# Squared ReLU of a decoder layer's MLP: which engine squares each tile for its rounded high part and its low rest, and from where

## The edit

ScalarE now makes the high part of a tile by its own Square of `relu`, directly behind the relu of the same tile, where it copied VectorE's square of the tile before. VectorE squares by a scalar_tensor_tensor, (bank max 0) times `relu`, so that one operand comes from the bank, and makes the low part of the same tile at once; it waits for `mid_hi` and for its own square. Since VectorE now reads the bank too, TensorE waits for `sq_ready` in place of `relu_done` before it writes a bank again. The tail of ScalarE's `mid_high(7)` behind the last relu is gone, since each tile has its own.

```diff
@@ relu_tile / mid_high, ScalarE
             def mid_high(n, c):
-                act.wait_ge(sq_ready, 8 * c + n + 1)
-                act.activation(mid[:, n, HI, :], sq[:, n % 2, :], ACT.Copy).then_inc(mid_hi, 1)
+                act.wait_ge(relu_done, 8 * c + n + 1)
+                act.activation(mid[:, n, HI, :], relu[:, n % 2, :], ACT.Square).then_inc(mid_hi, 1)
@@ mlp_step, ScalarE
                         relu_tile(n, c)
-                        if n > 0:
-                            mid_high(n - 1, c)
-                        if n == 7:
-                            mid_high(n, c)
+                        mid_high(n, c)
@@ mlp_step, VectorE
-                for n in range(9):
-                    if n < 8:
-                        dve.wait_ge(relu_done, 8 * c + n + 1)
-                        if n > 1:
-                            dve.wait_ge(mid_ready, 8 * c + n - 1)
-                        dve.tensor_tensor(sq[:, n % 2, :], relu[:, n % 2, :], relu[:, n % 2, :],
-                                          ALU.mult).then_inc(sq_ready, 1)
-                    if n > 0:
-                        dve.wait_ge(mid_hi, 8 * c + n)
-                        dve.tensor_tensor(mid[:, n - 1, LO, :], sq[:, (n - 1) % 2, :],
-                                          mid[:, n - 1, HI, :].bitcast(F32), ALU.subtract).then_inc(mid_ready, 1)
+                for n in range(8):
+                    a, j = divmod(n, 4)
+                    dve.wait_ge(relu_done, 8 * c + n + 1)
+                    if n > 1:
+                        dve.wait_ge(mid_ready, 8 * c + n - 1)
+                    dve.scalar_tensor_tensor(sq[:, n % 2, :], (pa if a else pj)[:, j, :], 0.0, relu[:, n % 2, :],
+                                             ALU.max, ALU.mult).then_inc(sq_ready, 1)
+                    dve.wait_ge(mid_hi, 8 * c + n + 1)
+                    dve.wait_ge(sq_ready, 8 * c + n + 1)
+                    dve.tensor_tensor(mid[:, n, LO, :], sq[:, n % 2, :], mid[:, n, HI, :].bitcast(F32),
+                                      ALU.subtract).then_inc(mid_ready, 1)
@@ second_first, TensorE
-                            pe.wait_ge(relu_done, j + 1 + 8 * c)
+                            pe.wait_ge(sq_ready, j + 1 + 8 * c)
@@ mlp_step, TensorE
-                            pe.wait_ge(relu_done, 4 * v + j + 1 + 8 * c)
+                            pe.wait_ge(sq_ready, 4 * v + j + 1 + 8 * c)
```

## The computation

```python
D_MODEL = 2048
SEQ = 512
D_FF = 4 * D_MODEL
...
    x = x + gate1[:, None, :] * mix

    h = _modulate(_rms_norm(x, norm2_g), shift2, scale2)
    y = jnp.square(jax.nn.relu(h @ w_mlp1)) @ w_mlp2
    return x + gate2[:, None, :] * y
```

## Baseline

| what | value |
|---|---|
| median of 3 runs | 2438.81 us (2431.74, 2439.72, 2438.81) |
| the profiled execution's own time | 2437.39 us |
| its span | 2435.6 us |
| TensorE (PE) busy | 97% of the span |
| VectorE (DVE), ScalarE (ACT), GpSimd (POOL) busy | 41%, 26%, 40% |
| granted TensorE clock, mean | 0.987 of full speed |

### One profiled run, no edit

How to read it: one execution, slowest core, us unless ns; L and a number is a source line. 1 busy time by engine, 2 the same in 40 slices (tenths; PEclk the granted TensorE clock), 3 DMA queues, 4 the chain that set the end, 5 groups by cost and what they waited for, 6 DMA issues and landing times.

```text
span 2435.6 us, 26802 instructions
## 1 busy us (share of the span) xinstructions
PE 2374.5 (97%) x10878; PEld 1926.7 (79%) x10878; DVE 990.3 (41%) x1365; ACT 640.1 (26%) x894; POOL 973.3 (40%) x414
## 2 busy tenths in 40 slices
PE   6999998999999999899999999999999999999999
PEld 4687687788878887788888888888888888888887
DVE  2237899877744777732022031131121221221121
ACT  4222332223223221232122232222221221221232
POOL 1233243234433334354444444444444444444442
PEclk8999999999999999999999999999999999999999
DMA  9975465667833532222333223322323223322331
GB/s 355 347 277 198 149 214 191 211 226 271 289 109 104 207 122 83 91 90 83 104 104 101 81 96 104 105 95 79 105 104 101 80 97 104 105 88 85 104 125 49
DMA packets 183695, 342.89 MB, mean 141 GB/s; under 512 B 4337, under 2 KB 31124, under 8 KB 182804
## 3 DMA queue, kind: packets, MB, share of 16 engines
q1 hardware_dynamic: 174944, 336.77, 40.4%
q10 hardware_dynamic: 8628, 4.28, 0.6%
HBM read 324.26 MB, written 16.78 MB: 140 GB/s over the span
## 4 chain that ended last, share of the span: by engine, by line
PE 87%; DVE 8%; DMA 3%; issue 1%; ACT 1%; SPq 0%; POOL 0%; ACTq 0%; DVEq 0%
PE pj L1189 51%; PE pa L1189 30%; DVE part_rows L1008 1%; DVE score L933 1%; DVE m L932 1%; DMA ada_first<-w_ada_in 1%; PE pa L1193 1%; PE pa L1261 1%; DVE sq L1165 1%; PE pa L1380 1%; DMA raw<-w_in_in 1%; DVE ada_acc L1008 1%; DMA resid<-xT_dram 1%; PE pa L1414 1%; PE pa L1437 1%
## 5 line engine op out<-in xcount | busy, mean ns | idle before, releaser
L733 POOL TENSOR_TENSOR w_lo<-raw,w_hi 128x1024 fp32r<-128x1024 f32 (+1 forms) x396 | 954.8, 2413 | 1400.1 <-ACT w_hi L501 1400.1
L501 ACT ACTIVATE w_hi<-raw 128x1024 fp32r<-128x1024 f32 (+1 forms) x396 | 416.1, 1054 | 1533.4 <-PE pj L1189 993.0
L1189 PE MATMUL pj<-h,w_hi 128*128 128x512 f32 x1664 | 520.9, 394 | 4.0 <-DVE h L828 2.5
L1189 PE MATMUL pj<-w_hi,h 128*128 128x512 f32 (+1 forms) x1536 | 482.1, 391 | 16.1 <-DVE rot L960 9.6
L1189 PEld LDWEIGHTS pj<-h,w_hi 128*128 128x128 f32 x1664 | 312.3, 190 | 76.3 <-issue 11.2
L1165 DVE TENSOR_TENSOR sq<-relu 128x512 f32<-128x512 f32 x64 | 160.5, 2508 | 517.0 <-ACT relu L689 517.0
L1189 PEld LDWEIGHTS pj<-w_hi,h 128*128 128x128 f32 x1536 | 287.6, 190 | 88.2 <-issue 24.8
L1189 PE MATMUL pa<-h,w_hi 128*128 128x512 f32 x1152 | 357.2, 391 | 0.0
L1189 PE MATMUL pj<-h,w_lo 128*128 128x512 f32 x832 | 326.0, 392 | 0.0
L1189 PE MATMUL pj<-mid,w_hi 128*128 128x512 f32 x1024 | 316.7, 390 | 5.6 <-DVE mid L1169 5.6
L1189 PE MATMUL pa<-mid,w_hi 128*128 128x512 f32 x1024 | 316.0, 390 | 0.0
(11 more groups left out here) (167 smaller groups left out, 1690.9 us busy)
## 6 DMA issues: line engine op xcount, KB each, us to landing
raw<-w_mlp_in SPq DMA_DIRECT2D x64, 2048.0 KB, 8.8
ada_rows<-w_ada_in SPq DMA_DIRECT2D x64, 1024.0 KB, 5.1
raw<-w_in_in SPq DMA_DIRECT2D x22, 2048.0 KB, 10.1
ada_first<-w_ada_in SPq DMA_DIRECT2D x32, 1024.0 KB, 9.8
raw<-w_out_in SPq DMA_DIRECT2D x8, 2048.0 KB, 8.0
ret<-ret_dram SPq DMA_DIRECT2D x32, 256.0 KB, 3.8
raw<-w_in_in SPq DMA_DIRECT2D x4, 1792.0 KB, 14.6
x_nat<-x_in SPq DMA_DIRECT2D x4, 1024.0 KB, 9.7
```

What stands on the lines that cost most here:

```text
L501: act.activation(split_chunk(w_hi, u, j), raw_chunk(u, j), ACT.Copy).then_inc(hi_done, 1)
L733: pool.tensor_tensor(split_chunk(w_lo, u, j), raw_chunk(u, j), split_chunk(w_hi, u, j).bitcast(F32), ALU.subtract).then_inc(lo_done, 1)
L1189: last = pe.matmul(dst, lhs[a], rhs[b], start=start and n == 0, stop=stop and n == 2)
```

## Timing with the edit

About level: a run takes 0.26% less time than it did.

| | before | changed |
|---|---|---|
| median | 2435.6 us (19 runs, 2429.4 to 2444.5) | 2429.5 us (19 runs, 2424.6 to 2436.2) |
| profiled execution, span | 2435.6 us | 2429.2 us |

The ratio is 0.9974, with a 95% interval of 0.9965 to 0.9984: 0.26% faster; the medians differ by 6.1 us. The interval leaves out 1, so the gain is real.

A forecast was written before the change was run, and what follows sets the result against it. TensorE carries 87% of the chain of waits, so only its standing still can be won. Eight pauses of 0.98 us make 7.8 us: 2438.81 - 7.8 = 2431.0 us, range 2424 to 2437.

The forecast's parts named there:

- Where the time lay: TensorE's pause in the second product of each of eight MLP steps: 0.98 us each, 7.8 us in all, goes wholly.
- Why TensorE waited: In the second product, tile 6's low part stood behind tile 7's square, which GpSimd held to 2.51 us.
- Tile 6 and tile 7 each with 5.2 us to spare: Second product: tile 6 ready about 1107.7, wanted 1112.90; tile 7 ready about 1113.2, wanted 1118.34.
- The banks: Banks come free about 0.8 us later; `pa` 3 is written 23 chunks after its relu; TensorE's cost nothing.
- Sizes of the new instructions: MLP tiles: VectorE's square 0.75 us, ScalarE's Square 0.62 us, held low part up to 1.9 us.
- The rule on bank operands: VectorE's square: the skill page gives 65 ns more from a bank, the trace 4 ns; the sum does not change.
- Rival A: Tops of steps: longer waits for issue give back 4.9 us, leaving 2.9 us, so 2435.9 us; chance 0.08.
- Rival B: VectorE's square still held by GpSimd; tile ready at 1108.4, still 4.5 us early, 2431.0 us; chance 0.06.
- Rival C: TensorE's clock falls in the MLP without pauses; eight stretches cost 16.4 us, so 2447.4 us; chance 0.03.
- Rival D: ScalarE reloads its function table around each Square, 2.6 us per tile within idle time, 2431.0 us; chance 0.01.
- The size of the whole: Whole kernel: 7.8 us saved, 0.32% faster, median 2431.0 us; span 7 to 9 us shorter.
- The clock: TensorE in the MLP: granted clock stays 1.00; a slower one was weighed only from running without a pause.

The follow-up runs named there:

- e4: The changed kernel, with TensorE taking kk 0 to 7 of the first output tile in one go; ratio 0.9969 against the kernel before.
- e5: The kernel before with VectorE's order changed, and TensorE taking kk 0 to 7 of the first output tile in one go; ratio 1.0010.
- e1: The kernel before with the order alone changed: low part directly behind its own square, ScalarE copying that same tile; ratio 0.9961.
- e2: The kernel before with the square's operand from the bank alone, order and ScalarE's copy as before; ratio 0.9975.
- e3: The kernel before with ScalarE's Square of relu as the high part alone, VectorE's square and order as before; ratio 1.0002.
- e6: The changed kernel with one unused reciprocal of 3.35 us on VectorE ahead of the low part of tile 6; ratio 0.9972 against the kernel before.
- e7: The changed kernel with three unused reciprocals on VectorE ahead of the low part of tile 6; ratio 1.0189 against the kernel before.
- e8: The kernel before, with VectorE's square also waiting until GpSimd has finished its subtraction; ratio 1.0003.

## Afterwards

### Why the prediction was right, and where it was off

- **Where the time lay**: right. Eight pauses, gone. Of the 8.6 us saved behind the cut, 7.8 are the pauses. The other 0.8 is about what the tops of the steps gave, where the wait for issue fell from 2.0 to 1.0 us; that was not forecast, and I can't show it to be the change's work, since this wait is anywhere from nothing (e4) to 1.3 us (e5) in the traces of the experiments.
- **Why TensorE waited**: right, and the experiments say more. The prediction described the order and the held square side by side and did not say what each is worth. The order alone removes the whole pause (e1), the bank operand alone 0.6 of 0.98 us (e2), ScalarE's square alone nothing (e3).
- **Tile 6 and tile 7 each with 5.2 us to spare**: right, measured 5.2 for both. For tile 6 it is tested from both sides, by e6 and e7. For tile 7 it is read from the trace; e4 shows only that the tile is in time when TensorE comes to it 4.76 us earlier.
- **The banks**: right in that TensorE waits for none, but one distance is wrong. `pa` 3 is written again in chunk 23 of the step, which is 7 chunks after the relu of tile 7 and not 23. At 5.44 us a chunk that is still some 38 us, for a bank that comes free 0.8 us later.
- **Sizes of the new instructions**: the term "0.75 for the square" was a little too high, 0.69 measured (690 to 692 ns in all 64). The row it was taken from, L1176 in the earlier trace rows, also multiplies by a column of `mod`, where the square has a constant; no run tests whether that is the 0.06 us. The Square of ScalarE took 0.636 us, for which 0.62 was taken. The held low part took 1.72 us, for which up to 1.9 was allowed. None of them is on the path.
- **The rule on bank operands** (the Trainium skill, "VectorE: DVE Perf Modes", section on the TRN2 errata): between two scalar_tensor_tensors with a column of `mod` the bank costs 4 ns, and the new square from the bank takes 692 ns, where the old one, a tensor_tensor from memory, takes 693 (e8). An estimate by that page's fixed parts is 65 ns more from the bank. The trace disagrees, and the measurement decides.
- **Rival A**, the gain given back at the steps' tops: wrong, the waits for issue did not grow. **Rival B**, the square still held: wrong, 0.69 us. **Rival C**, the clock falls without pauses: wrong. The window below is one of six alike that follow each other. **Rival D**: wrong, there is still one table load, and no gap behind the Squares.

```profile
1400.00:1600.00 200.00, 200.00 (x884) 165.57 (x884) 40.86 (x40) 52.38 (x61) 88.61 (x37) 1.00 0.31 102
```

- **The size of the whole**: 7.8 us was forecast, 6.1 by the medians (3.9 to 8.5 by the interval) and 8.6 by the trace behind the cut. The scatter of some 10 us ahead of the MLP is larger than the effect, which is why forecast and medians can't be told apart any further. It also made one sign come out wrong: the span was to be 7 to 9 us shorter and is 6.4 us shorter, since this execution was 2.15 us slower ahead of the cut.
- **The clock**: the only way to a slower clock that the prediction weighed was running without a pause. The MLP without pauses stays at 2.4 GHz (granted clock 1.00 in the window above). In e7 the clock fell to 1.2 GHz after pauses of 3.95 us, and with those of 0.86 us in the kernel before it did not (1.00 in the earlier trace rows).

### What to carry to other kernels

In a chain that alternates between engines, look at what stands between two links in an engine's own program before making a link faster: the low part of tile 6 ended 8.55 us after its square began. In e1 it ended after 3.89 us (1103.51 to 1107.40), though no instruction of the chain was faster, and that alone was worth all that the change brought. An instruction that is held by another engine appears busy, not idle, so compare its duration with the same operation elsewhere, and its end with the end of the neighbour. Where an effect is smaller than the scatter of whole runs, measure it in the trace from a common point on.

### What was unexpected of the hardware

- A pause of TensorE of 3.95 us cost 5.5 to 6.8 us, because the granted clock fell to 1.2 GHz and the next matmuls came 0.43 us apart instead of 0.23. Pauses of 0.86 us cost 0.98. So a pause can cost more than its own length.
- Whether an instruction of VectorE is held depended here on its operands and on who started first. With one operand in a bank it takes 0.69 us in the middle of GpSimd's subtraction. With both in memory, and begun after GpSimd, it ends 0.56 us after it, be it the square (before) or the low part (after). Begun ahead of GpSimd, it is not held, and GpSimd's instruction is the longer one. The kernel before shows both in a row at 939 us: L1076 has both operands in memory, starts 0.30 us ahead of GpSimd and takes 0.69 us, while GpSimd takes 2.65 us in place of 2.39; L1078, begun after it, ends at 943.09, 0.55 us after GpSimd.

```profile
939.89 2.65 POOL L733 TENSOR_TENSOR w_lo<-raw,w_hi 128x1024 fp32r<-128x1024 f32 x1 [2.79 <-ACT w_hi L501]
...
939.59 0.69 DVE L1076 TENSOR_TENSOR sq<-resid 128x512 f32<-128x512 f32 x1
940.32 2.77 DVE L1078 TENSOR_TENSOR ss<-ss,sq 128x512 f32<-128x512 f32 x1
```

- An operand in a bank costs a scalar_tensor_tensor of 128x512 next to nothing against memory: 751 and 747 ns.
